# One core, a hybrid encoder layer: S5 output round 0 ahead of the last modulation, two pairs of GLA output banks, the expert combine on TensorE

**Profile.** How to read it: one execution, slowest core, us unless ns; L and a number is a source line. 1 busy time by engine, 2 the same in 40 slices (tenths; PEclk the granted TensorE clock), 3 DMA queues, 4 the chain that set the end, 5 groups by cost and what they waited for, 6 DMA issues and landing times. The chain is left out here.

```text
span 1948.3 us, 26495 instructions
## 1 busy us (share of the span) xinstructions
PE 1790.3 (92%) x10747; PEld 1111.8 (57%) x10747; DVE 836.9 (43%) x1515; ACT 427.0 (22%) x825; POOL 157.7 (8%) x222
## 2 busy tenths in 40 slices
PE   6999989999997999999979999899999949999990
PEld 4575565665445688677657788668844423333330
DVE  3938401301106533445334555443365553445447
ACT  4212031003204211022311122301102112333332
POOL 2010000000000000111011111000000001222210
PEclk8899999999999999999979999899999969999995
DMA  9076561021004110110010000121250186888227
GB/s 321 33 92 171 204 205 44 1 49 44 0 0 81 35 33 11 34 33 22 22 23 13 2 13 13 40 55 33 98 182 29 49 313 221 296 292 301 100 76 285
DMA packets 143682, 188.58 MB, mean 97 GB/s; under 512 B 20913, under 2 KB 117801, under 8 KB 140377
## 3 DMA queue, kind: packets, MB, share of 16 engines
q1 hardware_dynamic: 129210, 155.70, 25.9%
q0 software_dynamic: 8112, 28.04, 4.1%
q10 hardware_dynamic: 6240, 3.15, 0.7%
HBM read 158.32 MB, written 27.37 MB: 95 GB/s over the span
## 5 line engine op out<-in xcount | busy, mean ns | idle before, releaser
L3307 PE MATMUL ex_ps<-ex_ring,ex_xt 128*64 x400 | 180.5, 605 | 4.9 <-DVE ex_xt L3536 4.9
L3309 PE MATMUL ex_ps<-ex_lane_in,ex_xt 128*64 128x512 f32 x400 | 180.5, 605 | 0.0
L3307 PEld LDWEIGHTS ex_ps<-ex_ring,ex_xt 128*64 128x64 f32 x400 | 55.6, 140 | 122.2 <-issue 122.2
L460 PE MATMUL fr_ps<-h,fr_w_gate 128*128 128x364 f32 (+1 forms) x384 | 121.8, 476 | 2.0 <-DMA fr_w_gate<-in_w_gate 2.0
L460 PEld LDWEIGHTS fr_ps<-h,fr_w_gate 128*128 128x128 f32 x384 | 72.9, 192 | 51.8 <-issue 8.8
L1768 PE MATMUL cv_ps<-h,late 128*128 128x364 f32 (+1 forms) x288 | 91.1, 476 | 3.0 <-PEq L3628 3.0
L3328 PE MATMUL ex_ps<-ex_ring,ex_inner_t 128*64 x200 | 91.2, 599 | 2.5 <-ACT ex_lane_down L3380 1.9
L3330 PE MATMUL ex_ps<-ex_lane_down,ex_inner_t 128*64 128x512 f32 x200 | 91.2, 599 | 0.0
L1768 PEld LDWEIGHTS cv_ps<-h,late 128*128 128x128 f32 x288 | 55.0, 193 | 36.6 <-issue 5.9
L3563 DVE COPY ex_inner_t<-ex_ps 128x256 f32<-128x256 f32 x25 | 10.6, 424 | 145.3 <-PE ex_ps L3318 145.3
L2379 PE MATMUL gd_ps<-h,out_w 128*128 128x364 f32 (+1 forms) x192 | 70.1, 499 | 2.8 <-DMA out_w<-in_w_in 2.8
(11 more groups left out here) (662 smaller groups left out, 3300.9 us busy)
## 6 DMA issues: line engine op xcount, KB each, us to landing
fr_y_cols<-in_w_ada SPq DMA_DIRECT2D x8, 2048.0 KB, 7.7
ex_ring<-in_w_exp_gate SPq DMA_DIRECT2D x16, 1024.0 KB, 7.8
ex_ring<-in_w_exp_up SPq DMA_DIRECT2D x16, 1024.0 KB, 11.8
ex_ring<-in_w_exp_down SPq DMA_DIRECT2D x16, 1024.0 KB, 12.9
ex_ring<-ys_dram SPq DMA_DIRECT2D x8, 1024.0 KB, 12.1
mix<-in_x_prompt SPq DMA_DIRECT2D x8, 512.0 KB, 10.9
glu_w_br<-in_w_ada SPq DMA_DIRECT2D x4, 1024.0 KB, 14.8
branch<-in_w_in SPq DMA_DIRECT2D x2, 2048.0 KB, 15.0
```

The source lines that it names most:

```text
L460: last = nc.tensor.matmul(ps[n][:, 0:width], w_gate[:, j % 2, k], g.h[:, k, at:at + width], start=k == 0, stop=k == KD - 1)
L3307: nc.tensor.matmul(gu_ps[s % 2][A], xt[:, s % 2, k, A], ring_part(place, 2 * FF * k, 2 * FF), start=k == 0, stop=k == KD - 1, skip_group_c ...
L3309: last = nc.tensor.matmul(gu_ps[s % 2][B], xt[:, s % 2, k, B], lane_in[:, s % 2, k], start=k == 0, stop=k == KD - 1, skip_group_check=True)
```

**Old kernel.**

- time, median of 3 executions: 1944.05 us (1941.03 to 1944.2)
- profiled execution: 1950.02 us, span 1948.3 us
- busy: TensorE, VectorE, ScalarE: 92%, 43%, 22%
- stretch 590 to 630 us (GLA loop): TensorE, VectorE, ScalarE busy: 30.34, 30.78, 18.71 us of 40; granted clock 1.00
- stretch 1915 to 1920 us (combine): TensorE, VectorE busy: 0.00, 4.89 us of 5; granted clock 0.50, DMA share 1.01, 426 GB/s

**Reference program.**

```python
mod = jax.nn.silu(c) @ p['w_ada'] + p['b_ada']          # six modulation vectors per request
sh1, sc1, g1, sh2, sc2, g2 = jnp.split(mod[:, None, :], 6, axis=-1)
h = rmsnorm(x, p['norm1_w']) * (1.0 + sc1) + sh1
z = h @ p['w_in']                                       # qa ka va ga ... u_c
# S5 (C): h_t = Lambda_bar h_{t-1} + B_bar u_t, y_t = Re(C h_t) + D u_t, then gelu
# GLA (A), per chunk of 64 tokens:
o = att @ vc + (qc * jnp.exp(b)) @ S
S = S * jnp.exp(b_last) + (kc * jnp.exp(b_last - b)).T @ vc
# after the mixers: top-2 of 16 experts per token, then
x = x + g2 * hier_moe(h, p)
y = rmsnorm(x, final_norm_w)
```

**Modification.** In the front, slab 7 of the modulation moves behind output round 0; the rounds use banks 6-7, 2-3, 6-7, 4-5, 6-7, 4-5; half of the eight row copies go to VectorE; and the first S5 projection piece waits for each 128 channels of its input instead of all. In the GLA loop the outputs use two pairs of banks (6-7 and 0-1), the turned keys move into the free half of bank 4, and attention of tile i+1 stands between the two halves of tile i's output. In the combine, TensorE adds a token's two rows with two identity matmuls into PSUM (all of an odd tile, the lower 512 columns of an even one, nothing of tile 0), and VectorE adds the sum.

```diff
+        Y_BANK = [6, 2, 6, 4, 6, 4]
...
-                if ct == 0:
+                if 0 < q < 3:
                     pe.wait_ge(even_done, 4 * READY[q])
                     pe.wait_ge(odd_done, 4 * READY[q])
...
                 for k in range(KD):
+                    if q == 0:
+                        pe.wait_ge(odd_done if k % 2 else even_done, k // 2 + 1)
...
-                if q % 2 and q < 15 or q == 14:
+                if q % 2:
                     late(q // 2)
...
-            pe.wait_ge(late_done, 8)
             for q, (p0, p1) in enumerate(ROUNDS):
-                if q >= 2:
+                if q == 1:
+                    late(KD - 1)
+                    pe.wait_ge(gate_done, 3 * EARLY)
+                elif q == 3:
+                    pe.wait_ge(late_done, 8)
+                elif q:
                     pe.wait_ge(y_done, 2 * (q - 1))
-                banks = ps[4 + 2 * (q % 2)], ps[5 + 2 * (q % 2)]
+                banks = ps[Y_BANK[q]], ps[Y_BANK[q] + 1]
...
+            dve.wait_ge(late_used, KD)
+            for c in range(4, 8):
+                row, bank = MOD[c]
+                nc.vector.tensor_copy(late_rows[row:row + 2, bank], ps[4 + bank][row:row + 2, :]).then_inc(late_done, 1)
...
+        def o_bank(i, half):
+            return ps[6 * (1 - i % 2) + half]
+        k_turn = ps[4][:, 2 * DV:2 * DV + 2 * P]
...
-                if i:
-                    pe.wait_ge(o_done, 2 * i)
+                if i >= 2:
+                    pe.wait_ge(o_done, 2 * (i - 1))
...
                 for c in chunks_of(i):
+                    if c:
+                        attention(i + 1)
                     pe.wait_ge(mid_done, 2 * i + c + 1)
...
+            for i in range(1, NT):
+                n = size(i)
+                pe.wait_ge(rows_in[i], 16)
+                if i >= 3:
+                    pe.wait_ge(S["part_added"], ADDED[i - 2])
+                for c in range(sums(i)):
+                    for k in range(2):
+                        last = nc.tensor.matmul(sum_ps[i % 2][c][0:n], g.ident[0:n, 0:n], rows[i][0:n, k, 512 * c:512 * c + 512], start=k == 0, stop=k == 1)
+                    last.then_inc(S["rows_summed"], 1)
...
-                dve.wait_ge(rows_in[i], 16)
-                nc.vector.tensor_tensor(x1[0:n, i], x1[0:n, i], rows[i][0:n, 0], ALU.add).then_inc(S["half_added"], 1)
-                dve.wait_ge(S["half_added"], i + 1)
-                nc.vector.tensor_tensor(x1[0:n, i], x1[0:n, i], rows[i][0:n, 1], ALU.add).then_inc(S["added"], 1)
+                high = slice(0 if i == 0 else 512, D)
+                if i % 2 == 0:
+                    dve.wait_ge(rows_in[i], 16)
+                    nc.vector.tensor_tensor(x1[0:n, i, high], x1[0:n, i, high], rows[i][0:n, 0, high], ALU.add).then_inc(S["half_added"], 1)
+                for c in range(sums(i)):
+                    half = slice(512 * c, 512 * c + 512)
+                    dve.wait_ge(S["rows_summed"], sum(map(sums, range(i))) + c + 1)
+                    nc.vector.tensor_tensor(x1[0:n, i, half], x1[0:n, i, half], sum_ps[i % 2][c][0:n], ALU.add).then_inc(S["part_added"], 1)
+                if i % 2 == 0:
+                    dve.wait_ge(S["half_added"], i // 2 + 1)
+                    nc.vector.tensor_tensor(x1[0:n, i, high], x1[0:n, i, high], rows[i][0:n, 1, high], ALU.add).then_inc(S["part_added"], 1)
```

More of the change, by code:

```diff
@@ L601, in _ @@
                 gates(j)
[L602 to L605, removed]
             for q, (p0, p1) in enumerate(ROUNDS):
+                if q == 0:
+                    act.wait_ge(late_used, KD)
+                if q == 1:
+                    for c in range(4):
+                        row, bank = MOD[c]
+                        nc.scalar.activation(late_rows[row:row + 2, bank], ps[4 + bank][row:row + 2, :], ACT.Copy).then_inc(late_done, 1)
                 for h in range(2):
                     act.wait_ge(y_psum, 2 * q + h + 1)
-                    nc.scalar.activation(y_cols[:, 2 * p0 + h:2 * p1:2], ps[4 + 2 * (q % 2) + h][:, 0:NB * (p1 - p0)].rearrange("p (a b) -> p a b", b=NB),
+                    nc.scalar.activation(y_cols[:, 2 * p0 + h:2 * p1:2], ps[Y_BANK[q] + h][:, 0:NB * (p1 - p0)].rearrange("p (a b) -> p a b", b=NB),
                                          ACT.Gelu_apprx_tanh).then_inc(y_done, 1)
@@ L1310, in unload_o @@
                             act.wait_ge(ssq_done, HEADS * i + 2 * half + a)
-                        nc.scalar.activation(o_sq[:], ps[6 + half][:, DV * a:DV * a + DV], ACT.Square,
+                        nc.scalar.activation(o_sq[:], o_bank(i, half)[:, DV * a:DV * a + DV], ACT.Square,
                                              accum_out=ssq[:, HEADS * i + h:HEADS * i + h + 1]).then_inc(ssq_done, 1)
-                    nc.scalar.activation(o_rows[:, i].rearrange("p (a h v) -> p h a v", a=2, h=2)[:, half], pair_of(ps[6 + half]),
+                    nc.scalar.activation(o_rows[:, i].rearrange("p (a h v) -> p h a v", a=2, h=2)[:, half], pair_of(o_bank(i, half)),
                                          ACT.Copy).then_inc(o_done, 1)
@@ L1320, in _ @@
                     act.wait_ge(ds_psum, 2 * (i - 1))
-                nc.scalar.activation(k_rows[:, i % 2], ps[i % 2][:, 0:2 * P], ACT.Copy).then_inc(k_rows_done, 1)
+                nc.scalar.activation(k_rows[:, i % 2], k_turn, ACT.Copy).then_inc(k_rows_done, 1)
                 if i:
@@ L1461, in _, with attention @@
             pe.wait_ge(k_done, 1)
-            for i in range(NT):
-                b = i % 2
+            def attention(i):
                 tile = slice(P * i, P * i + P)
-                if i >= 2:
-                    pe.wait_ge(k_rows_done, i - 1)
+                if i:
+                    pe.wait_ge(k_rows_done, i)
+                    pe.wait_ge(state_done, 2 * i - 1)
                 for a in range(2):
-                    last = nc.tensor.transpose(ps[b][:, P * a:P * a + P], k_all[:, a, tile], g.ident[:])
+                    last = nc.tensor.transpose(k_turn[:, P * a:P * a + P], k_all[:, a, tile], g.ident[:])
                 last.then_inc(k_turned, 1)
@@ L1478, in _ @@
                     last.then_inc(att_psum, 1)
+            attention(0)
+            for i in range(NT):
+                b = i % 2
                 pe.wait_ge(k_rows_done, i + 1)
@@ L1491, in _ @@
                 pe.wait_ge(att_done, 2 * i + 2)
-                if i:
-                    pe.wait_ge(o_done, 2 * i)
+                if i >= 2:
+                    pe.wait_ge(o_done, 2 * (i - 1))
                 for h in range(HEADS):
                     a, half = h // 2, h % 2
-                    nc.tensor.matmul(ps[6 + half][:, DV * a:DV * a + DV], att[:, b, h], g.gla_v[:, i, DV * h:DV * h + DV],
+                    nc.tensor.matmul(o_bank(i, half)[:, DV * a:DV * a + DV], att[:, b, h], g.gla_v[:, i, DV * h:DV * h + DV],
                                      start=a == 0, stop=False, skip_group_check=True)
                 for c in chunks_of(i):
+                    if c:
+                        attention(i + 1)
                     pe.wait_ge(mid_done, 2 * i + c + 1)
@@ L1502, in _ @@
                         rows = slice(GDK * half, GDK * half + GDK)
-                        last = nc.tensor.matmul(ps[6 + half][CHUNK * c:CHUNK * c + CHUNK, DV * a:DV * a + DV],
+                        last = nc.tensor.matmul(o_bank(i, half)[CHUNK * c:CHUNK * c + CHUNK, DV * a:DV * a + DV],
                                                 q_all[rows, a, P * i + CHUNK * c:P * i + CHUNK * c + CHUNK], state_mid[rows, c, a],
@@ L3174, in stage_experts @@
                                  "free_known weights_hot weights_summed weights_out weights_listed rows_weighed stored low_turned high_turned xt_out in_copied_act in_copied_dve down_copied gu_psum silu inner inner_turned inner_t "
-                                 "down_psum y_out gain_diff y_gain final_loaded half_added added ssq std rstd out_ready out_stored").split()}
+                                 "down_psum y_out gain_diff y_gain final_loaded half_added rows_summed part_added ssq std rstd out_ready out_stored").split()}
         rows_in = [sem(f"rows_in{i}") for i in range(NT)]
@@ L3188, in stage_experts @@
         low_ps, high_ps, gu_ps, down_ps, inner_ps = ps[0], ps[1], ps[2:4], ps[4:6], ps[6]
+        sum_ps = [ps[0:2], ps[2:4]]
         block = ctx.enter_context(nc.Block())
@@ L3193, in stage_experts, with sums @@
         ACT_K = 2
+        ADDED = [1]
+        for i in range(1, NT):
+            ADDED.append(ADDED[-1] + 2)
+        def sums(i):
+            return 0 if i == 0 else 1 + i % 2
         def ring_part(place, at, n):
@@ L3405, in _ @@
                 n = size(i)
-                act.wait_ge(S["added"], i + 1)
+                act.wait_ge(S["part_added"], ADDED[i])
                 nc.scalar.activation(square[0:n], x1[0:n, i], ACT.Square, accum_out=ssq[0:n, i:i + 1]).then_inc(S["ssq"], 1)
```

**Forecast.** The prediction took TensorE to bound the front, TensorE and VectorE to share the recurrence, and VectorE alone to set the end. Terms of 7.6 + 4 + 4, less a little, gave about 15 us: 1929 us, range 1923 to 1938.

**Outcome.** Run time went down by 1.2%.

The changed kernel takes 1920.92 us (median of 4 executions, 1917.08 to 1922.67), the kernel before 1944.12 us beside it. The ratio is 0.9879, 95% interval 0.9859 to 0.9900: 23.5 us less, between 19.4 and 27.4. The forecast was 1929 us with a range from 1923 to 1938, so the change gave more than the range allowed for.

What follows compares the result with a forecast made beforehand.

Steps and rivals of the forecast that it cites:

- two waits of TensorE: Front: waits of 2.53 us for the last modulation slab and 5.08 us for the row copies should vanish, 7.6 us.
- about 6 us of matmuls: Front: output round 0, about 6 us of matmuls, stands ahead of the last modulation slab and should help hide both waits.
- the finer waits before the first S5 piece: Front: waiting more finely before the first S5 piece may bring under 1 us more.
- VectorE's own chain: GLA loop: VectorE's chain of 4.06 us replaces the 4.65 us period, freeing 0.59 us in eight tiles, about 4 us.
- the second pair of output banks: GLA loop: a second bank pair lets VectorE's chain set the period, freeing about 4 of TensorE's 9 us of waits.
- the term: Combine: a pair of tiles takes about 5.8 instead of 7.65 us, first odd tile waits about 1.7 us; 4 us counted.
- The rival: Front and combine: late rows and half-clock sums cost 3 us per odd tile, front meets next landing; about 1950 us, slower 0.02.

**Why the prediction was wrong, and what the change did.**

The main cause of the gain is the front: two waits of TensorE are gone (7.2 us), and with them the half clock at which the work behind them had run (2.8 us), which the forecast left out. With the front's part alone the kernel took 1932.19 us where the kernel before took 1943.26, 11.9 us by the ratio of 0.9939 (interval 9.3 to 14.6). GLA alone gave 6.6 us (4.3 to 9.1), the combine alone 3.1 (1.2 to 5.2), and the whole 23.5. The forecast had 7.6 us (and under 1 us more), 4 and 4, about 15 in all. All three parts worked in the forecast direction, and the sizes of two were short.

- **Front, the step that failed: a wait was priced at its own length.** The forecast counted 2.53 us of waiting for the last modulation slab and 5.08 us for the row copies, and both went as said: 0.37 us is left. But it took "about 6 us of matmuls" for output round 0 from the profile before as that round's price. Behind the wait TensorE was granted 0.52 of its clock; without it the same 36 matmul instructions take 3.2 us at 1.00. That is 2.8 us that the forecast put at nothing, and it is shown apart from the wait: with matmuls of the identity put into the wait and the wait left as it was, round 0 took 3.2 us and the kernel 1939.66 us instead of 1944.12 (3.5 us less, between 1.6 and 5.2). The stretch from the sixth to the seventh gate fell by 10.2 us, from 29.4 to 19.2: 7.2 us of waits, 2.8 of clock, and 0.2 more.
- **The Trainium skill, "TensorE: Matmul & The Clock Gate", section "Why this matters for your kernels"**, asks for no long idle gaps between bursts of matmuls, since the clock then falls back. The traces agree, 1.00 before the 5.08 us wait and 0.52 behind it. They also show that shorter waits go either way: waits of 2.53 to 2.67 us for the same slab, in four executions, were followed by the slab in 1.90 us, waits of 2.70 and 2.74 us by the slab in 3.52 and 3.40, and a wait of 2.02 us for gate weights by 16 matmul instructions in 6.85 us that took 5.16 in other executions.
- **Front, the finer waits before the first S5 piece**, forecast at under 1 us, shortened their stretch by 1.6 to 2.8 us in the trace with that edit alone (61.8 us against 63.4 to 64.6). With the 10.2 us of the stretch above, that comes to 11.8 to 13.0 us, where the front's part alone gave 11.9. The time of the run with the finer waits alone, ratio 0.9997 (0.9987 to 1.0007), can't tell it from nothing.
- **GLA, the step that failed: 4 us, of a mechanism that was right.** The forecast said that VectorE's own chain would become the period, 4.06 us instead of 4.65. It is 3.97 us: with about 0.8 us a tile of added VectorE work the loop of nine tiles grew by 6.6 us, with 0.22 us a tile of added TensorE work by 0.4 us. The sum then took 0.59 us in eight tiles as about 4, when the tiles gave 0.68 each and the ends of the loop another 1 us: 41.7 to 35.3 us, 6.4 in all.
- **GLA, the means were misread.** The forecast named the second pair of output banks. With the banks alone the loop took 40.8 us, with the new order (attention of the next tile between the halves of a tile's output) alone 51.3. TensorE's 9.3 us of waits for the banks were slack: a circle of waits, from VectorE's product of the state through the second output half, the key transposes and the attention on TensorE back to VectorE, took 4.65 us a tile in any case. The order takes the attention out of that circle; the banks stop ScalarE's unloading from entering it.
- **The Trainium skill, "Perfetto Trace Analysis", section "Optimization Strategy"**, reads the same gap repeating in a kernel as a sign that buffers for the next tile may be missing. The trace agrees only in part: TensorE's wait for the banks repeated in eight tiles, and the second pair of banks alone brought 0.9 of 6.4 us.
- **Combine, the term was 4 us and measured 2.8 in the trace** (43.0 to 40.2 us; 3.1 with this part alone). The gain for a pair of tiles came as forecast, 5.79 us a pair instead of 7.58, about 7.2 us in four pairs. What was mis-sized is the wait for the first sums, 4.5 us. The forecast took 0.84 us as the cost of a 512-column matmul at half clock. The row that it read is one TensorE instruction, and a matmul here is two: four instructions and 3.5 us pass from the first rows of tile 1 (1887.49) until VectorE can add their first sum (1891.02). It waits 3.46 and 1.03 us in that tile, not about 1.7. With the clock held up by added matmuls the first sum came after 2.0 us, but its rows landed 1.2 us later, and the stage gained 0.2 us.
- **The rival**, that late rows and sums at half clock would hold VectorE up by 3 us in every odd tile while the front's earlier start met the next landing, showed in the first sums alone: behind tile 1 VectorE didn't wait for sums again, and the front kept its gain.

**What to carry to other kernels.**

Price a TensorE wait with what follows it: read the granted clock of the stretch behind the gap, and count the work there at full clock when the gap goes. A repeated wait may be slack; follow the circle of waits that sets the period (here VectorE, an output half, transposes, attention, VectorE), and test it by adding work to one engine at a time, since busy shares don't tell which engine binds. When work moves to an engine that was idle, take its cost per matmul from that stretch's clock and from the number of instructions that a matmul has.

**What the runs showed of the hardware.**

- TensorE was busy for 29.94 of 30 us in the GLA loop without being what bound it: two more transposes a tile, 0.22 us of work each time, lengthened the loop of nine tiles by 0.4 us. Its busy time held waiting: the same 13 instructions showed as 0.71, 0.83 and 1.28 us.
- In the combine's sums each 128x512 float32 matmul shows as two instructions. They follow one another every 0.86 us in the first sums, at low clock, and every 0.43 us later.
- The rows of the combine's tile 1 landed 7.4 us after the first load's issue in the changed kernel (7.2 to 7.6 in the other runs without added matmuls where the landing shows), and 8.6 us after it in both runs in which TensorE ran matmuls meanwhile. The cause is open.
